# Sums of squares over the residual chunks, made on VectorE instead of GpSimd

**Trace summary.** One profiled execution on the slowest core, in us unless ns is written; L12 is line 12 of the kernel. 1 busy time (PEld: TensorE's weight loads), 2 busy tenths in 40 slices (PEclk: granted clock), 3 DMA queues, 4 the chain that ended last, 5 costly groups with the idle time before them and its releaser, 6 DMA issues.

```text
span 1996.2 us, 23351 instructions; the slowest of 8 cores (1989.2 to 1996.2 us)
## 1 busy us (share of the span) xinstructions
PE 1911.7 (96%) x9210; PEld 905.8 (45%) x9210; DVE 667.5 (33%) x841; ACT 290.0 (15%) x443; POOL 289.9 (15%) x228
## 2 busy tenths in 40 slices
PE   4899999999999999996999999999999999998995
PEld 1545555554444444442444444444444444443442
DVE  5753312112111111142324143241432414334666
ACT  3221112112111111211000000000000000013432
POOL 0242301121111111340000000000000000025432
PEclk8899999999999999998999999999999999999997
DMA  9452114223434347428325164261642615434213
GB/s 235 80 100 46 25 33 85 54 43 72 87 64 87 72 85 154 131 43 137 69 59 105 36 113 73 54 110 32 112 75 53 114 33 107 81 68 85 43 43 127
DMA packets 20122, 160.84 MB, mean 81 GB/s; under 512 B 2352, under 2 KB 2480, under 8 KB 11312
## 3 DMA queue, kind: packets, MB, share of 16 engines
q0 software_dynamic: 10512, 133.70, 37.0%
q1 hardware_dynamic: 9504, 25.65, 3.8%
HBM read 284.64 MB, written 8.39 MB: 147 GB/s over the span
## 4 chain that ended last, share of the span: by engine, by line
PE 93%; DVE 2%; DMA 2%; issue 1%; SPq 1%; ACT 0%; DVEq 0%; POOLq 0%; POOL 0%; ACTq 0%
PE bank L636 93%; DMA big<-x_fm 1%; DMA big<-wflat 1%; DVE big L1069 1%; DVE big L1032 1%; SPq L1314 1%; PE bank L665 0%; DVE big L1184 0%; PE bank L722 0%; DVE big L1087 0%; PE bank L684 0%; DVE big L1212 0%; DVE big L1167 0%; DVE big L1026 0%; POOLq L1328 0%
## 5 line engine op out<-in xcount | busy, mean ns | idle before, releaser
L636 PE MATMUL bank<-big 128*128 128x512 bf16 (+2 forms) x9088 | 1877.5, 370 | 35.5 <-DVE big L1069 16.0
L636 PEld LDWEIGHTS bank<-big 128*128 128x128 bf16 x9088 | 890.7, 98 | 1023.2 <-issue 55.8
L1184 DVE TENSOR_TENSOR big<-big,bank 128x512 f32<-128x512 f32 x352 | 240.6, 687 | 60.2 <-PE bank L636 58.7
L1167 DVE TENSOR_TENSOR big<-bank,big 128x512 bf16<-128x512 f32 x88 | 60.9, 692 | 560.6 <-PE bank L636 552.3
L1225 POOL DMA_DIRECT2D big<-wflat x66 | 36.3, 550 | 1024.5 <-PE bank L636 1000.9
L988 ACT ACTIVATE big<-bank 128x512 f32<-128x512 f32 x88 | 52.5, 597 | 808.1 <-PE bank L636 801.8
L1245 POOL TENSOR_TENSOR big<-big 128x512 f32<-128x512 f32 x90 | 124.5, 1383 | 178.1 <-ACT big L883 173.5
L1141 DVE TENSOR_TENSOR big<-bank,big 128x512 f32<-128x512 f32 x32 | 22.1, 692 | 247.2 <-PE bank L636 243.7
L1069 DVE SCALAR_TENSOR_TENSOR big<-big 128x512 bf16<-128x512 f32 (+1 forms) x96 | 85.4, 937 | 7.4 <-ACT big L890 7.4
L1289 POOL TENSOR_TENSOR big<-big 128x512 bf16<-128x512 f32 x32 | 40.4, 1263 | 280.7 <-DVE big L1144 280.7
L883 ACT ACTIVATE big<-big 128x512 f32<-128x512 f32 x96 | 60.4, 629 | 135.4 <-DVE big L1153 88.7
(11 more groups left out here) (61 smaller groups left out, 314.4 us busy)
## 6 DMA issues: line engine op xcount, KB each, us to landing
big<-wflat POOLq DMA_DIRECT2D x50, 2048.0 KB, 16.5
big<-wflat POOLq DMA_DIRECT2D x16, 1536.0 KB, 12.3
big<-x_fm SPq DMA_DIRECT2D x16, 528.0 KB, 20.7
big<-x_fm SPq DMA_DIRECT2D x16, 512.0 KB, 24.7
out<-big SPq DMA_DIRECT2D x32, 256.0 KB, 2.7
big<-wflat POOLq DMA_DIRECT2D x2, 1024.0 KB, 16.9
big<-wflat POOLq DMA_DIRECT2D x4, 256.0 KB, 12.2
big<-p_fm POOLq DMA_DIRECT2D x1, 512.0 KB, 42.5
```

Source lines behind the costliest of these rows:

```text
L636: r = pe.matmul(out, lhsT=lhs(k), rhs=rhs(k), start=(k == 0), stop=(k == n - 1))
L1167: dve.tensor_tensor(out=f3[:, cc, tt * 512:(tt + 1) * 512], in0=ps("fu", b, cc, tt)[:, :], in1=sl_[it % 2], op=ALU.mult).then_inc(dve_done ...
L1184: dve.tensor_tensor(out=h[:, c, ts_], in0=h[:, c, ts_], in1=ps("fd", b, c, tt)[:, :], op=ALU.add).then_inc(dve_done, DVE.now("hd", b, c, tt))
```

**Timings so far.**

| what | value |
| --- | --- |
| time, median of 3 runs | 1998.09 us (1996.57 to 2376.89) |
| the profiled execution: its time, and its span on the slowest core | 1997.74 us, 1996.2 us |
| busy in that span: TensorE, VectorE, ScalarE, GpSimd | 1911.7, 667.5, 290.0, 289.9 us |
| matmuls of line 636 (nearly all) | 9088, 1877.5 us busy |
| GpSimd adds of 128x512 squares, line 1245 | 90, mean 1383 ns |
| VectorE adds of `fd` to h, line 1184 | 352, mean 687 ns |
| chain that ended last, by engine | TensorE 93%, VectorE 2%, DMA 2%, issue 1% |
| granted TensorE clock over the run | 0.98 on every core |

**Computes.**

```python
def rmsnorm(x, g):
    xf = x.astype(jnp.float32)
    y = xf * lax.rsqrt(jnp.mean(xf * xf, axis=-1, keepdims=True) + EPS)
    return (y * g.astype(jnp.float32)).astype(x.dtype)
...
        n = rmsnorm(h, g_mix[i])
        ...
        m = jax.nn.sigmoid(gate_a) * y_a + jax.nn.sigmoid(gate_b) * y_b
        h = h + jnp.einsum("bsd,de->bse", m, w_o[i])

        n2 = rmsnorm(h, g_ffn[i])
        f = jax.nn.silu(jnp.einsum("bsd,df->bsf", n2, w_gate[i])) * jnp.einsum("bsd,df->bsf", n2, w_up[i])
        h = h + jnp.einsum("bsf,fd->bsd", f, w_down[i])

        n3 = rmsnorm(h, g_ple[i])
        ple = jnp.einsum("bse,ed->bsd", p[i].astype(h.dtype), w_ple_proj[i])
        h = h + jax.nn.sigmoid(jnp.einsum("bsd,de->bse", n3, w_ple_gate[i])) * ple

    return rmsnorm(h, g_final)
```

**Change tried.** The 90 additions of squares move from GpSimd to VectorE. They stand in VectorE's program one chunk behind the update: after the update of chunk c comes the addition of the square of chunk c-1, and that of chunk 15 follows the loop. GpSimd's program keeps its loads, which now follow one another without the additions between them. Sizes and types stay as they were.

```diff
+        def add_square(name, sq, c, tt):
+            dve.wait_ge(act_done, ACT[sq, c, tt])
+            if c >= 2:
+                dve.wait_ge(dve_done, DVE[name, c - 1, tt])
+            dve.tensor_tensor(out=accn_[tt], in0=accn_[tt], in1=sqb_[c % 2], op=ALU.add).then_inc(dve_done, DVE.now(name, c, tt))
...
                 dve.tensor_tensor(out=h[:, c, ts_], in0=h[:, c, ts_], in1=ps("o", c, tt)[:, :], op=ALU.add).then_inc(dve_done, DVE.now("ho", c, tt))
+                if c >= 2:
+                    add_square("acc2", "sq2", c - 1, tt)
                 if tt == 1 and c >= 4:
                     norm_chunk("n2", "r2", c - 4, 0, G_FFN)
+            add_square("acc2", "sq2", 15, tt)
         for c in range(12, 16):
             norm_chunk("n2", "r2", c, 0, G_FFN)
...
+                    if b == NFB - 1 and c >= 2:
+                        add_square("acc3", "sq3", c - 1, tt)
                     if b == NFB - 1 and tt == 1 and c % 2 == 1:
                         norm_chunk("n3", "r3", 8 + c // 2, 0, G_PLE)
+                if b == NFB - 1:
+                    add_square("acc3", "sq3", 15, tt)
...
                 dve.tensor_tensor(out=h[:, c, ts_], in0=h[:, c, ts_], in1=tp_[it % 2], op=ALU.add).then_inc(dve_done, DVE.now("hp", c, tt))
+                if c >= 2:
+                    add_square("acc4", "sq4", c - 1, tt)
+            add_square("acc4", "sq4", 15, tt)
...
-        def sum_squares(name, sq, tt):
-            for c in range(1, 16):
-                pool.wait_ge(act_done, ACT[sq, c, tt])
-                if c >= 2:
-                    pool.wait_ge(pool_done, POOL[name, c - 1, tt])
-                pool.tensor_tensor(out=accn_[tt], in0=accn_[tt], in1=sqb_[c % 2], op=ALU.add).then_inc(pool_done, POOL.now(name, c, tt))
...
         load_up_to(LOAD_AT["O3"])
-        sum_squares("acc2", "sq2", 0)
-        load_up_to(LOAD_AT["FG0"])
-        sum_squares("acc2", "sq2", 1)
         for b in range(NFB):
             load_up_to(LOAD_AT[f"FG{b}"] + NSLOT - 1)
...
-        sum_squares("acc3", "sq3", 0)
-        load_up_to(LOAD_AT["PG2"])
-        sum_squares("acc3", "sq3", 1)
         load_up_to(LOAD_AT["PG3"])
-        sum_squares("acc4", "sq4", 0)
-        sum_squares("acc4", "sq4", 1)
```

More of the change, by code:

```diff
@@ L408, in dve_steps @@
             s.add("ho", c, tt)
+            if c >= 2:
+                s.add("acc2", c - 1, tt)
             if tt == 1 and c >= 4:
                 s.add("n2", c - 4, 0)
+        s.add("acc2", 15, tt)
     for c in range(12, 16):
@@ L430, in adds @@
                 s.add("hd", b, c, tt)
+                if b == NFB - 1 and c >= 2:
+                    s.add("acc3", c - 1, tt)
                 if b == NFB - 1 and tt == 1 and c % 2 == 1:
                     s.add("n3", 8 + c // 2, 0)
+            if b == NFB - 1:
+                s.add("acc3", 15, tt)
         mults(0)
@@ L451, in dve_steps @@
             s.add("hp", c, tt)
+            if c >= 2:
+                s.add("acc4", c - 1, tt)
+        s.add("acc4", 15, tt)
     for c in range(16):
@@ L473, in pool_steps @@
             s.add("m", c, tt)
-    for n in ("acc2", "acc3", "acc4"):
-        for tt in range(2):
-            for c in range(1, 16):
-                s.add(n, c, tt)
     return s
@@ L772, in tensor_program @@
                 if tt == 1 and c == 1:
-                    pe.wait_ge(pool_done, POOL["acc2", 15, 0])
+                    pe.wait_ge(dve_done, DVE["acc2", 15, 0])
                     sum_over_d("st2", 0, accn_[0])
@@ L797, in gate_up @@
                     if b == 0 and tt == 0 and cc == 0:
-                        pe.wait_ge(pool_done, POOL["acc2", 15, 1])
+                        pe.wait_ge(dve_done, DVE["acc2", 15, 1])
                         sum_over_d("st2", 1, accn_[1])
                     if last and tt == 1 and cc == 1:
-                        pe.wait_ge(pool_done, POOL["acc3", 15, 0])
+                        pe.wait_ge(dve_done, DVE["acc3", 15, 0])
                         sum_over_d("st3", 0, accn_[0])
@@ L838, in tensor_program @@
                 if tt == 0 and c == 2:
-                    pe.wait_ge(pool_done, POOL["acc3", 15, 1])
+                    pe.wait_ge(dve_done, DVE["acc3", 15, 1])
                     sum_over_d("st3", 1, accn_[1])
                 if tt == 1 and c == 1:
-                    pe.wait_ge(pool_done, POOL["acc4", 15, 0])
+                    pe.wait_ge(dve_done, DVE["acc4", 15, 0])
                     sum_over_d("st4", 0, accn_[0])
-        pe.wait_ge(pool_done, POOL["acc4", 15, 1])
+        pe.wait_ge(dve_done, DVE["acc4", 15, 1])
         sum_over_d("st4", 1, accn_[1])
@@ L879, in square @@
             if c >= 3:
-                act.wait_ge(pool_done, POOL[summed, c - 2, tt])
+                act.wait_ge(dve_done, DVE[summed, c - 2, tt])
             elif c == 1 and (summed, tt) != ("acc2", 0):
-                act.wait_ge(pool_done, POOL[summed, 15, 0] if tt == 1 else POOL["acc2" if summed == "acc3" else "acc3", 15, 1])
+                act.wait_ge(dve_done, DVE[summed, 15, 0] if tt == 1 else DVE["acc2" if summed == "acc3" else "acc3", 15, 1])
             act.activation(out=accn_[tt] if c == 0 else sqb_[c % 2], in_=h[:, c, tt * 512:(tt + 1) * 512],
```

**Outcome.** About level: a run takes 0.29% less time than it did.

| kernel | median of its executions | ratio to before, 95% interval |
| --- | --- | --- |
| before | 1997.5 us (10 executions) | 1 |
| changed | 1991.13 us (10 executions, 1989.9 to 1993.2) | 0.9971 (0.9962 to 0.998) |

By the ratio the kernel is faster by 0.29%, about 5.8 us of 1997.5. A few executions, above 2100 us, in which one die or both ran at a lower clock, count in the medians and in the ranges but not in the ratios. The profiled execution of the changed kernel took 1991.82 us, with a span of 1990.3 us on its slowest core (1996.2 before).

The account below looks back on a forecast made before the run. TensorE was taken to bound the kernel, with 93% of the chain matmuls. The terms -12.3 + 9 + 0.4 - 1.5 gave -4.4 us, so 1994 us was predicted, 8 in 10 between 1988 and 2001.

Parts of the forecast that it names:

- The term of the load: Block 0's up weights, issued after GpSimd's last addition: 9.32 us wait and about 3 us slow clock go, gain 12.3 us.
- The additions ahead of the last scaled chunk: Last block's down product, second half, VectorE full: fourteen additions near 0.65 us each cost 9 us, all on the path.
- the clock behind that longer gap: Behind the wait at the last block's second half: clock already low, so nothing added.
- the first norm: First norm wait, 5.72 us: two additions come in, five scalings no longer run beside GpSimd, +0.4 us.
- The tail: Last update shrinks from 1.64 to about 0.7 us, last addition from 1.30 to about 0.7: -1.5 us.
- The strongest counter-case that was named: Each addition between update and scaling costs 1 us with waits, 14 us; only 9.3 us come back: about 2002 us.

**Why the prediction was right.**

The forecast was 1994 us, 4 less than before, as the balance of a gain at one weight load and a cost behind the last feed-forward block. The kernel took 1991.1 us, and this balance is the cause of the outcome. The gain is the order of GpSimd's program. It issues all weight loads, and the up weights of the first block stood behind its last addition although their slot had been free for eight chunks; TensorE waited 9.3 us for them. With only two loads, that block's up and down weights, moved up and all additions left on GpSimd the kernel took 1985.6 us, ratio 0.9938. The cost is VectorE's extra additions behind the last block's second half. With only the loads held back again, the changed kernel took 2003.05 us, ratio 1.0028, slower than before.

The five terms of the forecast, as the slowest cores show them, add up to -5.1 us where -4.4 was forecast; the spans of these two cores (core 3 before, core 2 after) differ by 5.9. The term of the load was 1.2 us too large, and three others were together 1.9 us too unfavourable, so that the sum came out this close is in part luck.

- The load wait was said to return 12.3 us: 9.3 of waiting and 3 of slow matmuls behind it. It returned 11.1 on the slowest cores. The wait went wholly, as the load goes out 33 us ahead of the stage in place of 2 (30 us earlier by that measure, where 27 were expected); the slow matmuls were the term that was mis-sized. Two stops had left TensorE at a low granted clock twice, and with one stop left the slow stretch behind it is longer than the first of the two was. In the windows of the kernel before, the 16 matmuls behind each stop (one for the scaled chunks of the norm behind W_o, one for the load), and then those behind the gap in front of the last stage (busy us and count of TensorE, weight loads, VectorE, ScalarE, GpSimd; granted clock; DMA share, GB/s):

```profile
899.54:904.78 5.24, 5.24 (x16) 1.83 (x16) 0.00 (x0) 0.00 (x0) 0.00 (x0) 0.68 1.07 188
914.11:920.42 6.31, 6.31 (x16) 2.30 (x17) 0.00 (x0) 0.00 (x0) 0.00 (x0) 0.54 1.04 164
1842.78:1857.17 14.39, 14.39 (x54) 6.03 (x55) 2.68 (x4) 6.94 (x11) 10.14 (x9) 0.81 0.37 75
```

and after, the 32 matmuls in one run, and those behind the gap in front of the last stage:

```profile
897.90:907.71 9.81, 9.59 (x31) 3.94 (x33) 0.00 (x0) 1.88 (x2) 0.00 (x0) 0.70 0.98 159
1838.54:1852.12 13.58, 13.53 (x53) 5.87 (x55) 2.98 (x5) 3.16 (x5) 0.00 (x0) 0.85 0.69 129
```

The granted clock stands between its two levels in each, as a mean of 1.2 GHz (0.5) and 2.4 GHz (1.0). The two groups took 5.24 and 6.31 us, 11.55 together, and the run of 32 takes 9.81: 1.7 us less, not 3. At 0.216 us a matmul (16 in 3.45 us in the W_o stage) the 32 would take 6.9 us, so 4.6 us went to the low clock before and 2.9 still do.

- The additions ahead of the last scaled chunk were said to cost 9 us, 14 of about 0.65. TensorE's gap in front of the last stage grew from 3.88 to 12.31 us: 8.43, 0.60 each. With these fifteen alone put back on GpSimd the gap was 3.91 us again and the kernel took 1984.25 us. They cost their full length because VectorE had no idle time there: two updates and one scaling filled 1.86 us for each two chunks, against 1.73 us of TensorE's work (eight matmuls at 0.216 us), and the next stage waits for the last scaling. Elsewhere the 75 other additions cost nothing that can be seen: chunks come every 3.45 us in the W_o stage, of which VectorE needs 2.1.

- No more was added for the clock behind that longer gap, because it was low already. Right to within 0.8 us, and in the kernel's favour: 14.39 us before, 13.58 after. It held for seven of the eight cores. On core 6, not the slowest, these matmuls had run at 2.4 GHz throughout before (11.65 us, mean granted clock 1.00) and took 13.34 us after.

- At the first norm, behind W_o, 0.4 us more were expected and 0.16 less came: the five scalings that had run beside a GpSimd addition, 4.40 us in all, now take 3.5 (a first of 0.74, and four in 2.74).

- The tail was said to return 1.5 us and returned 1.51 (the wait for the last sum, 5.29 to 3.78 us). The last update of h has two operands in on-chip memory and so stood against GpSimd's addition. The listing of this instruction before (count, duration min/median/max in ns), then of the additions on GpSimd, then of the same update after:

```profile
L1212 DVE TENSOR_TENSOR big<-big x32: 676/686/1737, 1854.1 to 1972.9; 128x512 f32<-128x512 f32 x32
```

```profile
L1245 POOL TENSOR_TENSOR big<-big x90: 1250/1267/1759, 791.1 to 1975.5; 128x512 f32<-128x512 f32 x90
```

```profile
L1231 DVE TENSOR_TENSOR big<-big x32: 683/690/693, 1847.0 to 1967.8; 128x512 f32<-128x512 f32 x32
```

The update's median did not move (686 to 690 ns), its worst case fell from 1737 to 693. The updates in the second half of the last block, which read one operand from the matmul's banks, took 681 ns at most before, though GpSimd added beside them almost without a pause (15 additions in 23.96 us, the longest 1725 ns). The Trainium skill, "SBUF — State Buffer", section "SBUF: two separate sides", says that VectorE with two operands in SBUF and GpSimd take turns at a shared pair of ports, a whole instruction each, and this trace agrees: 1737 ns at worst beside the additions, 693 without them.

The Trainium skill, "GPSIMD Engine Reference", section "Engine selection", sends elementwise adds to VectorE, as GpSimd takes about twice as long with two inputs. The trace agrees on the instruction: 1267 ns in the median against 686. It does not follow that the move pays. GpSimd's slower additions ran in time that nobody waited for, and here they cost only through the loads that stood behind them and in the last two steps of the tail; moved, they cost 8.4 us in the one place where VectorE was full.

The strongest counter-case that was named (additions of 1 us with their waits, 2002 us) did not come: an addition one chunk behind its update finds its square ready and starts beside the end of the instruction ahead of it, every 0.60 us.

**What to carry to other kernels.**

An engine that both computes and issues loads delays every load by the work that stands ahead of it in its program: look at when the slot came free and when the load went out, and move the issue before moving the work. Before moving work to a faster engine, look at each stretch for the idle time of that engine; where it is the last to finish, the work costs its full length however fast it is. When a change has two parts, four kernels (neither, each, both) tell what each is worth: here the part that was in the title lost 0.3% and the part that came along gained 0.6%.

**What the runs showed of the hardware that was not expected.**

The same gap does not always lower TensorE's clock. With the last block's fifteen additions put back, all eight cores had a gap of 3.9 us in front of the last stage. On four of them (0, 3, 4 and 6) the matmuls behind it ran at 2.4 GHz from the first (mean granted clock 1.00), on the others the mean was 0.8. Two windows of that kernel over the same 54 matmuls, core 3 and then core 5:

```profile
1828.36:1840.01 11.65, 11.65 (x55) 5.38 (x55) 1.03 (x2) 6.15 (x9) 10.11 (x9) 1.00 0.40 72
```

```profile
1829.92:1844.26 14.34, 14.34 (x54) 6.04 (x55) 2.68 (x4) 6.95 (x11) 10.11 (x9) 0.81 0.44 87
```

The work takes 11.65 us on one and 14.34 on the other, a difference of 2.7 us between cores that do the same. Behind the gap of 12.3 us, in the changed kernel, all eight cores were between: 13.3 to 13.6 us. In that kernel the cores kept their sides from stop to stop: the same four were also the faster ones behind the first norm (8.4 to 8.6 us for the 32 matmuls, against 8.8 to 9.8) and at the last sum (1.10 us against 2.05). The kernel before shows it too, with core 6 alone at 2.4 GHz behind its 3.9 us gap. What decides between the cores was not tried.
